# Prompt attention of a hybrid decoder step: the transpose of the softmax weights moves from the probability banks to the output bank, with a ScalarE copy

**Profiler page.** One profiled execution on the slowest core, in us unless ns is written; L12 is line 12 of the kernel. 1 busy time (PEld: TensorE's weight loads), 2 busy tenths in 40 slices (PEclk: granted clock), 3 DMA queues, 4 the chain that ended last, 5 costly groups with the idle time before them and its releaser, 6 DMA issues. The chain is left out here.

```text
span 2437.6 us, 34859 instructions
## 1 busy us (share of the span) xinstructions
PE 2253.6 (92%) x13904; PEld 1472.1 (60%) x13904; DVE 975.7 (40%) x2346; ACT 572.6 (23%) x1186; POOL 466.2 (19%) x664
## 2 busy tenths in 40 slices
PE   7999998999769688859999999999999999999998
PEld 3444766666436355546667754688888888744443
DVE  3101001333223254446666722476777666400210
ACT  3000001333112133337666721110111101000100
POOL 0304311222010334401122310122232232000000
PEclk9999997999978789989999999999999999999999
DMA  6812113777286767842224332266665623600110
GB/s 207 256 73 81 47 39 119 298 280 281 86 279 230 296 266 316 346 161 87 79 79 135 76 95 78 87 232 200 205 227 191 225 87 88 225 0 1 63 38 17
DMA packets 162358, 376.32 MB, mean 154 GB/s; under 512 B 44230, under 2 KB 100910, under 8 KB 144271
## 3 DMA queue, kind: packets, MB, share of 16 engines
q1 hardware_dynamic: 128284, 148.68, 19.3%
q0 software_dynamic: 25216, 149.43, 15.9%
q10 hardware_dynamic: 8698, 75.99, 9.0%
HBM read 345.71 MB, written 99.65 MB: 183 GB/s over the span
## 5 line engine op out<-in xcount | busy, mean ns | idle before, releaser
L2667 PE MATMUL ff_ps<-ff_hx,ff_aw 128*128 128x264 f32 x2464 | 553.0, 387 | 0.9 <-DVE ff_hx L2906 0.9
L2667 PEld LDWEIGHTS ff_ps<-ff_hx,ff_aw 128*128 128x128 f32 x2464 | 469.3, 191 | 81.7 <-issue 1.2
L369 PE MATMUL in_ps<-in_w,in_xT 128*128 128x512 f32 (+1 forms) x512 | 199.6, 545 | 0.0
L814 DVE CUSTOM_DVE_ANT_0 pa_L<-pa_psS,pa_T 128x512 f32<-128x512 f32 (+3 forms) x288 | 138.8, 532 | 59.6 <-PE pa_psS L670 57.9
L794 ACT ACTIVATE pa_L<-pa_L,pa_nm 128x640 f32<-128x640 f32 (+3 forms) x192 | 141.9, 741 | 45.6 <-DVE pa_nm L824 43.6
L369 PEld LDWEIGHTS in_ps<-in_w,in_xT 128*128 128x128 f32 x512 | 95.2, 190 | 93.9 <-issue 85.3
L491 DVE TENSOR_SCALAR in_yout<-in_ps 128x512 f32<-128x512 f32 (+2 forms) x44 | 26.1, 593 | 301.6 <-PE in_ps L369 192.1
L670 PE MATMUL pa_psS<-pa_kT,pa_qT 64*128 64x512 f32 (+3 forms) x576 | 114.9, 505 | 18.7 <-POOL pa_qT L737 18.7
L1057 DVE COPY cmp_KT<-cmp_psT 128x512 f32<-128x512 f32 x128 | 88.5, 692 | 97.6 <-PE cmp_psT L973 96.5
L383 PE MATMUL in_ps<-in_xT,in_w 128*128 128x352 f32 x384 | 113.9, 459 | 0.0
L983 PE MATMUL cmp_psH<-cmp_KT,pre_w 64*64 64x512 f32 x1024 | 113.3, 592 | 0.0
(11 more groups left out here) (380 smaller groups left out, 3025.3 us busy)
## 6 DMA issues: line engine op xcount, KB each, us to landing
out_new_a_k_s<-in_cache_a_k ACTq DMA_DIRECT2D x8, 4088.0 KB
out_new_a_v_s<-in_cache_a_v ACTq DMA_DIRECT2D x8, 4088.0 KB
ff_aw<-in_w_up SPq DMA_DIRECT2D x44, 512.0 KB, 7.0
in_w<-in_w_in SPq DMA_DIRECT2D x5, 2048.0 KB, 18.6
sel_space<-in_cache_a_k SPq DMA_DIRECT2D x8, 1024.0 KB
sel_space<-in_cache_a_v SPq DMA_DIRECT2D x8, 1024.0 KB
ff_hx<-in_w_down SPq DMA_DIRECT2D x14, 512.0 KB, 4.3
sel_space<-in_cache_a_k SPq DMA_DIRECT2D x24, 256.0 KB
```

Of the source, the lines that this page charges most:

```text
L369: mm = pe.matmul(ps[0:n, b, 0:width], xT[:, k, t * P:t * P + n], w[:, ch % WBUF, k, 0:width], start=(k == 0), stop=(k == KC - 1))
L814: dve.tensor_tensor_reduce(L[:, u % 3, h, 512 * x:512 * x + n], psS[:, c % 2, h, 0:n], T[:, it % 2, h, SEQ - w + 512 * x:SEQ - w + 512 * x ...
L2667: mm = pe.matmul(ps[:, bank_of(x, j, g), 0:H2], aw[:, j % 2, at, k, :], hx[:, bt, k, g * H2:g * H2 + H2], start=(k == 0), stop=(k == KH - 1))
```

**Timings so far.**

| | before |
|---|---|
| median of 3 runs | 2439.43 us (2431.22 to 2440.83) |
| profiled execution | 2439.43 us |
| its span, first to last instruction | 2437.6 us |
| mean granted TensorE clock | 0.959 |
| PE matmuls in the stage of prompt attention, first start to last start | 1072.9 to 1416.2 us |

**Computes.**

```python
logits = jnp.einsum('nbqgrd,nbkgd->nbgrqk', qb, kb) * ATT_SCALE + bias   # masked
m = jnp.max(logits, axis=-1, keepdims=True)
p = jnp.where(mask, jnp.exp(logits - m), 0.0)
out = einsum('nbgrqk,nbkgd->nbqgrd', p / sum(p), v)
```

**Modification.** The transposed weights no longer travel with the probabilities. The transpose of `rgB` leaves the last bank of `psT` and is issued by PE after the products of the same unit, into the second half of that unit's buffer of `psO`; it counts on `s_pv`, which now rises by 3 a unit. ACT copies it from there to a new tile `Rs` (four buffers), as the last thing of its turn. DVE's `finish` takes its second operand from `Rs` and waits for that copy (`s_rs`) as well. A unit has 2 nk blocks in `psT` in place of 2 nk + 1, which changes the number of banks and so which engine copies which. The waits that protect `PT` and `rgB` now count on `s_pv`.

```diff
-        bank0.append(bank0[-1] + -(-(2 * nk + 1) // 4))
+        bank0.append(bank0[-1] + -(-2 * nk // 4))
...
-        PT = m.sb("PT", [P, 3, 2 * SEQ + P])
+        PT = m.sb("PT", [P, 3, 2 * SEQ])
...
+        Rs = m.sb("Rs", [P, 4, P])
...
+        s_rs = m.sem("weight_row_copied")
...
-                    for x in range(x0, min(x0 + 4, 2 * nk + 1)):
+                    for x in range(x0, min(x0 + 4, 2 * nk)):
                         j, h = x // 2, x % 2
-                        if x < 2 * nk:
-                            turned = L[:, u % 3, h, j * P:j * P + P]
-                        else:
-                            pe.wait_ge(s_rg, u + 1)
-                            turned = rgB[:, u % 4, :, :].rearrange("p h d -> p (h d)")
-                        mm = pe.transpose(psT[:, b % 3, (x - x0) * P:(x - x0) * P + P], turned, ident[:, :])
+                        mm = pe.transpose(psT[:, b % 3, (x - x0) * P:(x - x0) * P + P],
+                                          L[:, u % 3, h, j * P:j * P + P], ident[:, :])
                     mm.then_inc(s_tr, 1)
...
+                pe.wait_ge(s_rg, u + 1)
+                pe.transpose(psO[:, u % 2, P:2 * P], rgB[:, u % 4, :, :].rearrange("p h d -> p (h d)"),
+                             ident[:, :]).then_inc(s_pv, 1)
...
                     if u >= 4:
-                        pool.wait_ge(s_tr, bank0[u - 3])
+                        pool.wait_ge(s_pv, 3 * (u - 3))
...
                     if u >= 3:
-                        act.wait_ge(s_wt, u - 2)
+                        act.wait_ge(s_pv, 3 * (u - 2))
...
+                if s >= 3:
+                    u = s - 3
+                    act.wait_ge(s_pv, 3 * (u + 1))
+                    if u >= 4:
+                        act.wait_ge(s_wt, u - 3)
+                    nc.scalar.activation(Rs[:, u % 4, :], psO[:, u % 2, P:2 * P], ACT.Copy).then_inc(s_rs, 1)
...
                     if u >= 3:
-                        dve.wait_ge(s_wt, u - 2)
+                        dve.wait_ge(s_pv, 3 * (u - 2))
...
             def finish(u):
                 it, ki, p, qt, j0, nk = parts(u)
-                dve.wait_ge(s_pv, 2 * (u + 1))
-                w = PT[:, u % 3, 2 * nk * P:(2 * nk + 1) * P]
+                dve.wait_ge(s_rs, u + 1)
+                dve.wait_ge(s_pv, 3 * (u + 1))
...
-                dve.tensor_tensor(o, psO[:, u % 2, 0:P], w, ALU.mult).then_inc(s_wt, 1)
+                dve.tensor_tensor(o, psO[:, u % 2, 0:P], Rs[:, u % 4, :], ALU.mult).then_inc(s_wt, 1)
```

More of the change, by code:

```diff
@@ L785, in _ @@
                         x0 = 4 * (b - bank0[u]) * P
-                        w = min(512, (2 * nk + 1) * P - x0)
+                        w = min(512, 2 * nk * P - x0)
                         act.wait_ge(s_tr, b + 1)
```

**Outcome.** Slower: a run takes 2.9% more time than it did.

The changed kernel takes 2507.28 us (median of 4 runs, 2506.16 to 2515.3) against 2435.32 us for the kernel before in the same comparison: ratio 1.0288, 95% interval 1.0262 to 1.0315. It is 72 us slower; 71 were forecast. The profiled execution took 2500.79 us with a span of 2499.0 us.

A forecast was written before the change was run, and what follows sets the result against it. PE bounds the kernel before; the change closes an ACT-DVE loop that bounds long turns. 47.2 + 24.7 - 2.4 + 1.4 = 70.9 us on 2439.4 gives 2510 us, range on record 2480 to 2537.

The forecast's parts named there:

- the short turns: First three turns of each eight-turn pass: PE stays the bound, -1.0 to +0.8 us a pass, -0.2 taken.
- the removed bank wait: PE's rgB transpose waiting 1.45 us for DVE's bank copy, 8 passes: removal saves 11.6 us only if PE bounds.
- the change of shape on PE: Reordered transpose of rgB costs PE one more change of work shape, 0.09 us taken: 8.6 us, counting only where PE bounds.
- The closed round: Loop of logits, exps, Rs copy, multiply, next logits across DVE and ACT: sets five long turns a pass, +5.90 or +6.17 us.
- the long turns: Last five of a pass's eight turns: 24.11 us in place of 18.21 in kinds 0 and 1, 47.2 us over 8 passes.
- The length of a round: Logits to end of exps, 3.07 to 5.35 us in turns 51 to 55, plus 0.51 us a turn to close it.
- the hand-over from ACT to DVE: Gap from the end of ACT's copy to DVE's multiply: 0 to 0.21 us, 0.10 taken.
- the end of the stage: Last products and multiply, with no logits to hide their waits: +1.4 us.
- The clock: Rival: PE, waiting in long turns, also drops to half clock, +19 us over 12 passes, 2529 us; chance 0.07.
- signs of being wrong: Copy right after PE's products in long turns, stage clock below 1.00, or short turns over 1 us longer, meaning bank copies hold the round.
- kind 2 with the end: Long turns of the 4 passes of kind 2, +6.17 us each, 24.7 us, plus 1.4 us at the stage's end.

The follow-up runs named there:

- the place of the copy: Changed kernel with ACT's copy Rs ahead of both exps of its turn, 2442.3 us, or between them, 2451.41 us; behind both is the changed kernel, 2507.28 us.
- the wait alone: Kernel before plus one wait: DVE's multiply of unit s-3 also waits until the exps of turn s have ended; 2506.16 us, ratio 1.0313.
- the other banks: DVE copies each unit's third bank (second of two), not every third of the stage: kernel before 2423.57 us, with one added exps-to-multiply wait 2472.86 us.
- the copy made twice: Changed kernel with ACT's copy made twice a unit behind the exps, first into a tile nobody reads; 2514.77 us, ratio 1.0335.
- DVE's own copy: Changed kernel, but DVE instead of ACT copies the transposed weights from PSUM, right ahead of its multiply; 2435.52 us, ratio 1.0012.

**Why the prediction was right, point by point.**

The mechanism and the size of the effect hold. Three smaller steps do not: the short turns, what the removed bank wait is worth, and the price of the change of shape on PE.

- *The closed round sets the long turns.* Right, and shown: by the place of the copy (ahead, between, behind: long turns of 17.30, 18.92, 23.52 us), by the wait alone, with the other banks at the length summed (22.71 us), and by the copy made twice. The strict order of the queues, which the Trainium skill states ("PSUM — Partial Sum Buffer", section "Engine vs sequencer instructions"), is what the three places rest on; the trace agrees, since the copy moved with its place and never passed the exps.
- *The length of a round.* The part from logits to exps was right (3.07 again). What closes it was put at 0.51 us and measured 0.40: the hand-over from ACT to DVE is 0.03, not 0.10; the copy adds 0.16, not 0.18, and the step to the logits is 0.21, not 0.23. So the 8 passes of kinds 0 and 1 gained 43.2 us in their long turns, not 47.2, and those of kind 2, with the end of the stage, 23.2, not 26.1.
- *The short turns.* This step failed in sign: -2.4 us forecast, +2.8 measured over the 12 passes. The larger part of the miss, some 3 us, is the half clock in two passes (next point); the rest is banks that come late. The prediction named such a wait for a first bank that DVE copies, and took its mean too low; it held ACT's bank copies to be free because they "stand ready in PSUM". In fact a fourth bank cannot be transposed until the first is copied, and that copy is behind DVE's logits, as in turn 16 (first line), or behind Rs in ACT's queue, as in turn 56 (the other lines):

```profile
1135.37 0.44 PE L690 MATMUL pa_psT<-pa_ident,pa_L 128*128 128x128 f32 x2 [2.15 <-DVE pa_PT L847]
...
1312.36 0.66 PE L690 MATMUL pa_psT<-pa_ident,pa_L 128*128 128x128 f32 x4 [0.33 <-DVE pa_PT L847]
1314.81 0.69 PE L690 MATMUL pa_psT<-pa_ident,pa_L 128*128 128x128 f32 x2 [1.80 <-ACT pa_PT L789]
1315.43 2.83 PE L711 MATMUL pa_psO<-pa_PT,pa_V 128*64 128x128 f32 x24
```

  At the full clock, the short turns take 12.91 us where a DVE bank is late in the first of them, 12.10 where one is late in the second, and 11.63 where neither is, though PE waits 1.80 us for ACT's bank there. That is less than the 12.11 of before: most of this wait lies ahead of the first logits, in the long turns, where PE has time to spare.

- *The clock.* Held to be a rival with a chance of 0.07; it came in two of twelve passes, as a part and not as a case of its own. The twelve products (24 records) above take 2.83 us where they took 1.53 in the kernel before. In the windows of the two passes' short turns the granted clock is 0.88 and 0.87:

```profile
1241.05:1255.31 14.26, 12.90 (x121) 9.34 (x122) 5.63 (x26) 6.68 (x21) 2.45 (x6) 0.88 0.01 1
1314.51:1327.69 13.18, 12.88 (x121) 9.44 (x122) 5.51 (x26) 6.61 (x21) 2.45 (x6) 0.87 0.00 1
```

  Passes with the same banks and the full clock took 12.91 and 11.63 us, so it cost 1.4 and 1.6 us. Two of the prediction's signs of being wrong thus came in part: the clock of the stage is 0.99, and in these two passes the short turns lengthened by more than 1 us. On the mean of the passes they lengthened by 0.2, and the bank copies do not hold the round, as the long turns of 23.52 us with either banks show. The Trainium skill ("Perfetto Trace Analysis", section "Matmul Optimizations") has the matmul engine's power go with its utilization; the trace agrees so far as the clock fell during or behind waits of PE; but it stayed full behind others of the same length, and through long turns with PE busy for 19.17 of 23.52 us.
- *The bank wait of 1.45 us.* That its removal does not help in a closed round was too strong. In the banks of the changed kernel it holds: the fifth and the eighth pass still have a wait of 1.45 us for a DVE bank in their last turn, and their long turns take 23.52 us like the others. With the old banks it does not: in the version with the wait alone the same wait grew to 3.77 us, and the long turns took 24.47 us in place of 22.71. That it would be 11.6 us with PE as the bound was too much: by itself it gave 8.3 of stage time, since part of it came back in the short turns.
- *The change of shape on PE.* Mis-sized, though it did not weigh in the sum. From rgB to the scores is 1291.96 - 1291.70 = 0.26 us less 0.11 for the transpose, 0.15 us and not 0.09; from the products to rgB it is 0.15 too (0.37 less two products of 0.11). 96 x 0.15 = 14 us, the other end of the range given. With an open round the change did not pay either: the versions with the copy ahead and with DVE's own copy lie 0.5% and 0.1% behind the kernel before, and with the other banks in both, DVE's own copy has a stage 13.1 us longer than the kernel before (347.8 against 334.7), close to these 14.

The misses of -4.0, -2.9 and +5.2 us (long turns; kind 2 with the end; short turns) nearly cancel; that the 71 us come so close to the 69.2 measured on the stage is in part luck.

**What to carry to other kernels.**

When an engine makes a small thing for another one, ask what stands ahead of it in its queue and when that ends, not how busy the engine is: here 0.26 us of work behind exps that end 2.2 us after they are needed closed a loop of two engines, both idle for 40% of the stage, and the change cost 72 us. Write down, for each wait added, the chain back to the waiting engine itself; if it comes back, its length is a floor on the turn. Moving the small instruction ahead of the long one opened the loop and gave back 59 of the stage's 69 us; what it left was a new wait of ACT for PE and the price on PE.

**What the runs showed of the hardware that was not expected.**

A change of shape on PE cost 0.15 us between products (128x64 weights) and a full transpose and again from there to the scores, when only 0.09 from transposes to products. The hand-over from an ACT instruction to a DVE instruction already waiting took 0.03 us, in all 96 units. PE's granted clock fell to half during or behind a single wait of 3.77 us, in each of the eight passes of kinds 0 and 1 of the version with the wait alone; in six of them it made the next ten products take 2.40 us in place of 1.31.
